# The first unit's q|g projection behind its seven k|v blocks, with x staged eight deep

### What is the reference?

```python
def hybrid_layer(x, norm_g, w_in, b_forget, ..., w_out):
    h = rmsnorm(x, norm_g)
    proj = jnp.einsum('bsd,dp->bsp', h, w_in)          # q, k, v, gate of each group, and forget logits
    o_sb = stick_breaking_attention(q_sb, k_sb, v_sb)  # 8 heads of 64
    o_ch = chunked_relpos_attention(rmsnorm(q_ch), rmsnorm(k_ch), v_ch, rel_bias)
    o_fx = forgetting_attention(rmsnorm(q_fx), rmsnorm(k_fx), v_fx, log_f)
    mixed = jnp.concatenate([o_sb * silu(g_sb), o_ch * silu(g_ch), o_fx * silu(g_fx)], axis=-1)
    return x + jnp.einsum('bsm,md->bsd', mixed, w_out)
```

### What does the change do?

The q|g matmuls of unit 0 move from behind each slice to behind all seven blocks. Their eight weight slices need eight places at once: two stay in `wqg`, the others go to `vst`, `pt`, `qst` and the end of `kst`, which unit 0 has not used yet. Raw x gets eight half slots in place of four. The first squares of the row copies come later in the list, the last ones earlier, and most times in `AT` differ a little.

```diff
-XS = 4
+XS = 8
-AT = {"p0": 1.223, "kv1": -0.084, "kv1b": 0.109, ..., "xk": 0.761, "x1": 0.389, ...,
-      "n0": 1.26, "nk": 1.019, "nl": 0.377, "nlk": 0.238, "lead": 0.831, ..., "q1": 0.433, "pq": 0.405, ...}
+AT = {"p0": 1.002, "kv1": -0.133, "kv1b": 0.124, ..., "xk": 0.914, "x1": 0.499, ...,
+      "n0": 3.459, "nk": 0.612, "nl": -0.009, "nlk": 0.303, "lead": 0.999, ...,
+      "q0": 5.382, "q0k": 0.409, "g0": -0.164, "g0k": 0.1}
...
-        at(t + AT["q1"], "chunk", "qg", 0, k)
-        at(AT["p0"] + k + AT["pq"], "qg", 0, k)
+        at(AT["q0"] + AT["q0k"] * k, "chunk", "qg", 0, k)
+        at(KT + AT["g0"] + AT["g0k"] * k, "qg", 0, k)
...
-        start.append(start[-1] + len(blocks(u - 1)) + (1.5 if u == 1 else 0))
+        start.append(start[-1] + len(blocks(u - 1)) + (2 if u == 1 else 0))
...
-            t = t0 + j + (1.5 if u == 0 else 0)
+            t = t0 + j + (2 if u == 0 else 0)
...
-        at(t0 + nb + when("qev", u), "qev", u)
+        at((KT + AT["g0"] + 8 * AT["g0k"] if u == 0 else t0 + nb) + when("qev", u), "qev", u)
...
-        vlate = rawkv[:, 2 + NB:, :].rearrange("p a c -> p (a c)")
-        xraw = [vlate[:, i * HALF:(i + 1) * HALF] for i in range(XS)]
+        vall = rawkv[:, 2:, :].rearrange("p a c -> p (a c)")
+        xraw = [vall[:, i * HALF:(i + 1) * HALF] for i in range(XS)]
...
+        def qg_cols(u, k):
+
+            if u or k < 2:
+                return [wqg[:, k % 2, i, :] for i in range(2)]
+            if k < 4:
+                return [vst[:, k - 2, 4 * i:4 * i + 4, :].rearrange("p b c -> p (b c)") for i in range(2)]
+            if k < 6:
+                return [pt[:, k - 4, 2 * i:2 * i + 2, :, :].rearrange("p b v q -> p (b v q)") for i in range(2)]
+            if k < 7:
+                return [qst[:, i, :, :].rearrange("p h t -> p (h t)") for i in range(2)]
+            return [kst[:, KS - 2 + i, :] for i in range(2)]
...
-                return [wqg[:, k % 2, i, :] for i in range(2)]
+                return qg_cols(u, k)
...
             for i in range(XS):
                 load_x(i)
-                if i:
-                    load_chunk(i)
+                if i and i % 2 == 0:
+                    load_chunk(i // 2)
...
-                    if XORD[step] + XS < NRAW:
-                        load_chunk(XORD[step] + XS)
+                    if XS // 2 + XORD[step] < NRAW:
+                        load_chunk(XS // 2 + XORD[step])
...
-                    if what == "qg" and KT * u + k >= 2:
+                    if what == "qg" and u:
                         act.wait_ge(s_qgk, KT * u + k - 1)
...
                     if u:
                         act.wait_ge(s_qn, u)
+                    else:
+                        act.wait_ge(s_rs, 1)
...
+                    else:
+                        act.wait_ge(s_qgk, KT)
...
-                        ins = nc.tensor.matmul(psQ, xs[:, x, k, OWN * P:SEQ], wqg[:, k % 2, w, :],
+                        ins = nc.tensor.matmul(psQ, xs[:, x, k, OWN * P:SEQ], qg_cols(u, k)[w],
```

More of the change, by code:

```diff
@@ L83, in width @@
     return P * len(blocks(n // HU))
[L88 to L92, removed]
[17 rows of a table removed]
[L110 to L115, removed]
+AT = {"p0": 1.002, "kv1": -0.133, "kv1b": 0.124, "bl": 0.74, "rw0": -0.127, "xk": 0.914, "x1": 0.499, "x1k": 1.061,
+      "n0": 3.459, "nk": 0.612, "nl": -0.009, "nlk": 0.303, "lead": 0.999, "k1": 0.431, "kvev": 1.918,
+      "knorm": -0.017, "kturn_stick": 0.97, "kturn": 1.301, "qg": 1.459, "qgw": 3.887, "kvw": 1.824, "qev": -3.078,
+      "qturn": 0.893, "first": 0.357, "first_2": 1.271, "span": 1.541, "span_2": 1.401, "span_3": 1.097,
+      "span_4": 0.54, "lag": -1.142, "half": 0.57, "values": 0.448, "recip": 2.216, "weigh": 2.31, "vsplit": 2.812,
+      "gfin": -0.474, "gturn": 0.647, "gather": 1.363, "mixhi": 3.288, "first_5": 0.741, "span_5": 0.491,
[16 rows of a table added]
+      "weigh_0": 0.105, "knorm_5": 0.052, "rsl": 0.336, "k1b": 0.341, "wox": 0.72, "woxk": 0.495, "wok": 0.494,
+      "wokk": -0.31, "wog": 0.964, "wogk": 0.37, "wov": -0.426, "wovk": 0.204, "wor": 0.344, "work": 0.191,
+      "wolo_x": -0.975, "wolo_k": -0.041, "wolo_g": -0.98, "wolo_v": -0.633, "wolo_r": 0.513, "wo0": -0.105,
+      "wo": 0.112, "wo_late": 3.705, "wo_last": 4.493, "vl": 0.184, "vlk": 0.22, "vals": 0.455, "vstep": 0.291,
+      "vev": 0.129, "first_4": 0.761, "qg_2": 1.02, "kscale": 0.359, "vev_1": 1.007, "softplus": 1.653,
+      "fsum": 1.005, "fturn": 0.408, "q0": 5.382, "q0k": 0.409, "g0": -0.164, "g0k": 0.1}
@@ L301 @@
 in_step("kvev", "kturn")
+assert PLAN.index(("qg", 0, KT - 1)) < min(i for i, s in enumerate(PLAN) if s[0] in ("pturn", "qturn") or s[:2] == ("kturn", 1))
 assert all(CHUNK["chunk", "kv", 0, k] < CHUNK["chunk", "kv", 0, k + 1] for k in range(KT - 1))
@@ L360 @@
 KPLACE, KBEHIND = key_places()
+assert all(KPLACE[0, i, h][0] < KS - 2 for i in range(HU) for h in range(2))
 LATE = sorted(set(range(KS)) - {KPLACE[LU, i, h][0] for i in range(HU) for h in range(2)})
```

### What does the profiler show before the change?

The page is one execution under the profiler, slowest core; times in us unless marked ns, Lnnn a source line. Parts: engine busy times, 40 slices in busy tenths (PEclk is TensorE's granted clock), DMA queues, the critical chain, the costliest instruction groups (busy, mean ns, idle before and its releaser), DMA issues.

```text
span 391.7 us, 6166 instructions; the slowest of 8 cores (387.9 to 391.7 us)
## 1 busy us (share of the span) xinstructions
PE 371.8 (95%) x2102; PEld 316.1 (81%) x2102; DVE 251.0 (64%) x485; ACT 259.1 (66%) x518; POOL 124.4 (32%) x154
## 2 busy tenths in 40 slices
PE   8899997999999999999999999999999698969995
PEld 5678885999999887778887888887888597959884
DVE  3454529556658946767785647487668787775672
ACT  4555889845655969556786555586557867668751
POOL 1010310022113232463352333245224325339182
PEclk9989999999999999999999999999999998999999
DMA  7999776301011600441233308061339635168621
GB/s 191 296 277 284 194 238 171 101 27 55 2 54 28 161 1 2 87 134 28 62 127 84 105 0 270 27 161 55 118 97 269 154 122 148 36 194 240 190 75 54
DMA packets 23902, 48.19 MB, mean 123 GB/s; under 512 B 2672, under 2 KB 3264, under 8 KB 23872
## 3 DMA queue, kind: packets, MB, share of 16 engines
q1 hardware_dynamic: 23696, 47.66, 42.5%
q0 software_dynamic: 32, 0.01, 0.1%
q10 hardware_dynamic: 144, 0.13, 0.1%
HBM read 47.23 MB, written 0.56 MB: 122 GB/s over the span
## 4 chain that ended last, share of the span: by engine, by line
PE 72%; DVE 9%; ACT 8%; issue 4%; DMA 3%; POOL 2%; SPq 0%; ACTq 0%; DVEq 0%; POOLq 0%
PE ps L1305 37%; PE ps L1355 6%; PE ps L1323 6%; PE ps L1398 5%; PE ps L1407 4%; PE ps L1438 4%; PE ps L1420 4%; PE ps L1340 3%; DMA z<-xn 3%; DVE wkv L1064 2%; PE ps L1368 2%; DVE rb L1183 2%; POOL z L808 1%; ACT kst L953 1%; DVE kst L1109 1%
## 5 line engine op out<-in xcount | busy, mean ns | idle before, releaser
L1305 PE MATMUL ps<-wkv,xs 128*128 128x512 f32 (+2 forms) x1002 | 229.2, 368 | 3.7 <-DVE wkv L1064 2.1
L1305 PEld LDWEIGHTS ps<-wkv,xs 128*128 128x128 f32 x1002 | 168.1, 190 | 32.9 <-DVE wkv L1064 3.5
L1064 DVE TENSOR_TENSOR wqg<-wraw,wqg 128x512 fp32r<-128x512 f32 x48 | 36.6, 762 | 18.1 <-ACT wqg L870 17.6
L770 POOL TENSOR_TENSOR kmr<-kms,mhalf 128x4 f32<-128x4 f32 x26 | 29.0, 1115 | 50.5 <-DVE kms L1079 50.5
L1355 PE MATMUL ps<-wqg,xs 128*128 128x512 f32 x144 | 42.4, 403 | 0.2 <-DVE wqg L1064 0.2
L1189 DVE TENSOR_TENSOR pt<-ps,pt 128x512 fp32r<-128x512 f32 (+1 forms) x42 | 26.8, 642 | 21.7 <-ACT pt L1004 21.2
L808 POOL TENSOR_TENSOR z<-z,rb 128x1024 f32<-128x1024 f32 x8 | 18.8, 2344 | 67.6 <-DVE rb L1183 67.6
L1004 ACT ACTIVATE pt<-ps 128x512 fp32r<-128x512 f32 (+1 forms) x42 | 23.2, 560 | 25.1 <-PE ps L1407 24.9
L870 ACT ACTIVATE wqg<-wraw 128x512 fp32r<-128x512 f32 x50 | 31.4, 628 | 11.7 <-DMA wraw<-w_qg 11.5
L1064 DVE TENSOR_TENSOR wkv<-wraw,wkv 128x512 fp32r<-128x512 f32 (+1 forms) x51 | 35.0, 706 | 5.4 <-ACT wkv L870 4.8
L870 ACT ACTIVATE wkv<-wraw 128x512 fp32r<-128x512 f32 (+1 forms) x57 | 34.3, 631 | 3.0 <-DMA wraw<-w_kv 1.8
(11 more groups left out here) (141 smaller groups left out, 532.2 us busy)
## 6 DMA issues: line engine op xcount, KB each, us to landing
wraw<-w_qg SPq DMA_DIRECT2D x48, 256.0 KB, 4.9
wraw<-w_kv SPq DMA_DIRECT2D x39, 256.0 KB, 4.8
wraw<-w_o SPq DMA_DIRECT2D x24, 256.0 KB, 4.8
rb<-decay_scratch SPq DMA_DIRECT2D x8, 512.0 KB, 5.5
rawkv<-xT SPq DMA_DIRECT2D x15, 256.0 KB, 7.1
wraw<-w_kvf SPq DMA_DIRECT2D x8, 260.0 KB, 6.0
z<-xn SPq DMA_DIRECT2D x4, 512.0 KB, 6.1
rb<-xn SPq DMA_DIRECT2D x4, 512.0 KB, 6.1
```

Of the source, the lines that this page charges most:

```text
L770: nc.gpsimd.tensor_tensor(kmr[:, i % 4, :], kms[:, :], mhalf[:, 0:HU], ALU.pow).then_inc(s_kmr, 1)
L1064: nc.vector.tensor_tensor(lo, shaped(chunk_raw(c), lo), hi.bitcast(F32), ALU.subtract).then_inc(s_wlo, 1)
L1305: ins = nc.tensor.matmul(ps[:, at, 0:w0], xk, wkv[:, k, w, 0:w0], **flags)
```

### How fast was the old version?

| What | us |
|---|---|
| time, median of 3 runs (394.92 to 396.44) | 395.99 |
| profiled execution, its own time | 393.92 |
| its span on the slowest core | 391.7 |
| PE busy | 371.8 |
| PEld busy | 316.1 |
| DVE busy | 251.0 |
| ACT busy | 259.1 |
| POOL busy | 124.4 |

### What was expected?

The prediction took TensorE to bound the opening, apart from two stretches where it is not free: 396.0 - 3.5 (stop and low clock) - 1.2 (idle at 60 to 70 us) + 0.2 (late q|g weights) = 391.5 us, range 388.0 to 395.5.

### Faster or slower?

Faster: a run takes 0.78% less time than it did.

The changed kernel takes 392.7 us (median of 8 runs) against 396.1 us for the kernel before, measured beside it: ratio 0.9922, 95% interval 0.9901 to 0.9942. The forecast was 391.5 us, range 388.0 to 395.5.

The account below looks back on a forecast made before the run.

Parts of the forecast that it names:

- The row copies on ScalarE cause the stop behind the second slice: Opening, after the second q|g group: first row copy takes 9.81 us, in-order ScalarE holds x splits behind it; TensorE stops 1.55 us.
- The stop and the clock behind it cost 3.5 us: Opening: 1.55 us stop plus 1.93 us because the next 21 matmuls take 6.99 us, not 5.06, at clock 0.58.
- These 3.5 us should go whole, because x and k|v stay ahead of TensorE: Opening: later row squares, x staged eight deep and 256 KB less q|g weights per slice save all 3.5 us.
- Half of the 2.4 us idle in 60 to 70 us goes, 1.2 us: End of the opening: an earlier last row square saves 1.2 us of TensorE's idle time; VectorE's splits stay as many.
- the last two row squares: Opening: said to run at 53.34 us, so the evacuations, which need the row scales, begin late in 60 to 70 us.
- Late q|g weights cost 0.2 us, as the transfers fill their queues to about 45 us: Opening: 0.2 us set against the gain, as transfers fill the queues to about 45 us, share 0.96 at 30 to 40.
- The rival of the forecast: ScalarE work bunches near 45 us, TensorE stops 3 us, clock falls 2 us: about 397.5 us; chance of slower 0.08.

Follow-up runs that it names:

- The opening alone: Changed kernel with the times of units 2 to 5 and of the output projection as before: 407.26 us against 407.84; on a third chip 396.28 against 395.18.

### Why the time came out as forecast, and the mechanism only in part

The time lies about 0.3% above the forecast, but mostly for reasons that the forecast did not have; that it came so near is luck. **The main cause of the measured gain is the later schedule, not the opening.** In the profiled executions of the two kernels the first head's scores, with which the opening ends, begin at 71.8 us before and 72.2 us after, on the mean of the eight cores. In the fifth unit, from the 17th head's scores to the 21st's, it takes 34.6 us before (34.0 to 35.0 on the cores) and 33.0 after (32.9 to 33.0).

The times of units 2 to 5 and of the output projection alone, put into the kernel before, give the same 33.0 us there, and took 394.43 us against 396.14: ratio 0.9959 (0.9940 to 0.9977). They shorten a stop of TensorE in the fifth unit, behind VectorE's splits of the turned weights, from 1.94 to 1.08 us, and bring its idle time in 300 to 350 us from 8.0 to 7.1 us. That stop is 0.9 of the 1.6 us; the rest was not traced to a wait. Another 1.2 us lies between the first head's scores and the 17th's (244.2 us before, 243.0 after). The changed kernel with the later times as before keeps the new times of units 0 and 1, and has 243.5 us there; the kernel before with the later times has 244.5. Which of the first units' times bring it was not tried.

On a chip that grants the full clock, that kernel with the later times as before took 396.28 us against 395.18: ratio 1.0031 (1.0008 to 1.0054). So the change of the opening, by itself, is no gain there.

Point by point:

- *The row copies on ScalarE cause the stop behind the second slice.* Right. With only the squares (and the copies from the third on) later in the kernel before, no core stops there any more, and TensorE's idle time in 10 to 20 us fell to 0.4 us, from 1.1 us in the trace of before; in the changed kernel it is 0.0 us.
- *The stop and the clock behind it cost 3.5 us.* Mis-sized. That was the slowest core. The mean idle time of the eight cores in that stretch is 1.1 us, and the clock of 20 to 30 us was 0.83 on that core and 1.00 on the seven others.
- *These 3.5 us should go whole, because x and k|v stay ahead of TensorE.* **This is the step that failed.** The stop went, but another came. The argument looked at the first row copy alone; there are two row buffers and eight copies, and the queue that issues them also issues the weights. In the changed kernel, on a chip at full clock, the third copy lands 12.57 us after its issue, while the transfers run at 1.01 of their engines, and ScalarE waits 5.66 us for it. The next copy and the q|g weights behind it are issued only after its square; from 30 to 34 us the transfers are at 0.33, and a q|g slice costs ScalarE another 3.46 us. TensorE stops for 2.58 us at 40 us, after which its clock falls to 0.50. The idle time in 10 to 70 us is 4.0 us there, on the mean of the cores, against 3.6 in the trace of before. With row copies 3 to 8 left out the same kernel took 388.2 us, 5.1 us less: that is what the copies, their bytes and the waits for them cost together.
- *The chip on which the result was measured* shows another face of it: idle time in 10 to 70 us fell from 3.6 to 1.9 us on the mean of the cores, but the granted clock lay near 0.81 for some 22 us of the opening on the slowest core (0.88, 0.82, 0.98 and 0.91 in the four stretches from 10 to 50 us; the shortfalls sum to 0.41 x 10 us, divided by 0.19). At 40 matmuls in place of 45 in 10 us that is, by estimate, 2.4 us, which is more than the idle time that went and fits an opening that ends 0.4 us later than before. ScalarE waits as long as on the other chip, 6.51 us for the third copy, but TensorE stops only 0.72 us in 40 to 50 us. That the low clock hides the waits, because TensorE then needs its operands later, is argued from this and not shown by a run. The opening alone was not timed on that chip.
- *Half of the 2.4 us idle in 60 to 70 us goes, 1.2 us.* Half as much: the mean of the cores went from 2.2 to 1.6 us. The row that was read as the last two row squares is one square and the reading of its sum; the seventh square ran at 47.58 us already, so one square was late and not two.
- *Late q|g weights cost 0.2 us, as the transfers fill their queues to about 45 us.* Mis-sized, and in the wrong place: the slice that waited 3.46 us was a link in the stop at 40 us, and it came late because its issue waited for a square, not because the transfers were full (their share in 30 to 40 us was 0.62 on the slowest core of the chip of the result, where the forecast had 0.96).
- *The times of the later units* were not in the sum at all. By themselves they brought about 1.6 us; on top of the new opening, at full clock, 2.9 us.

The rival of the forecast, that splits, squares and evacuations bunch up on ScalarE, TensorE stops for 3 us and the clock falls for 2, came close in size to what happened at full clock (2.58 us, at 40 us rather than 45). Its cause was another: ScalarE was not crowded there but stood, 5.66 and 3.46 us, for transfers. It was given too little weight; what keeps the total on the faster side is the schedule behind the opening.

### What carries over to other kernels?

When a wait of an in-order engine is moved back, follow every later link of the same buffer chain, and what else its queue of loads issues: here two buffers for eight copies brought the wait back at the third copy, and weights stood behind it. Read the transfers' share beside each such wait: near 1 it is bytes, far below it is order. A change that comes with new times for the whole schedule is two changes; time each alone before crediting the one that has a story, and compare the times at which the same matmul starts in both traces, stage by stage. One limit may also hide another (here perhaps the clock and the copies); the runs do not settle that.

### What did the runs show of the hardware?

The granted clock has a third value beside the two of 1.2 and 2.4 GHz (0.50 and 1.00 in the rows). On the chip of the result the changed kernel runs at 0.82 to 0.85 in 20 to 30 us on all eight cores, having run matmuls since 5 us; the kernel before had 1.00 there on seven cores. On another chip, where the kernel before took 407.8 us, a kernel with full data and the changed opening had 0.81 in every 10 us from 20 to 70 us on all eight cores, with 40 matmuls in 10 us. On a third, where the kernel before took 395.2 us, the changed kernel never had it in 10 to 40 us, with the same instructions and data. On the chip of 407.8 us two kernels without row copies 3 to 8 differ only in what they write to the high part of x: with full data the mean granted clock of the cores over the whole run was 0.92 in the runs that its ratio rests on, with zeros it was 0.995 to 0.996.

The Trainium skill, "TensorE: Matmul & The Clock Gate", section "Seeing it yourself", describes a peak-current limiter that takes a die to 13/16 of the clock when three or more of its cores run dense matmuls, and says that it depends on the data and that zeros do not trip it. The 0.81 and the pair of runs with and without zeros agree with that, though only the high part of x is zero here. It adds that the limit holds while the load lasts: on the chip of the result the clock was back at 0.96 to 0.99 in 30 to 40 us, on cores whose TensorE was busy throughout, so this case differs.
